# A hybrid block with 32 experts on one core: routing from unnormalised rows, two weight units sent ahead of the first gather, and a prologue by halves of the tokens

**Profiler page.** The page is one execution under the profiler, slowest core; times in us unless marked ns, Lnnn a source line. Parts: engine busy times, 40 slices in busy tenths (PEclk is TensorE's granted clock), DMA queues, the critical chain, the costliest instruction groups (busy, mean ns, idle before and its releaser), DMA issues.

```text
span 1916.3 us, 27160 instructions
## 1 busy us (share of the span) xinstructions
PE 1808.8 (94%) x9348; PEld 1388.5 (72%) x9348; DVE 1609.5 (84%) x1542; ACT 1155.8 (60%) x884; POOL 217.6 (11%) x175
## 2 busy tenths in 40 slices
PE   4999999999789949999999999999999999999993
PEld 4989998989658836777777777777777777777761
DVE  4589888988877567998998998998998998988974
ACT  4544555554343136777777777777777777777751
POOL 1000000000000020121121121121121121121110
PEclk8999999999999969999999999999999999999997
DMA  3322222222233178999999999999999999999935
GB/s 107 89 78 68 75 75 74 80 67 75 68 115 133 47 268 314 359 370 364 362 366 366 357 372 366 360 360 378 357 363 373 360 367 376 363 367 368 365 115 237
DMA packets 169024, 485.01 MB, mean 253 GB/s; under 512 B 12137, under 2 KB 94057, under 8 KB 135392
## 3 DMA queue, kind: packets, MB, share of 16 engines
q1 hardware_dynamic: 161248, 465.71, 66.5%
q0 software_dynamic: 7744, 18.89, 2.9%
HBM read 476.16 MB, written 16.78 MB: 257 GB/s over the span
## 4 chain that ended last, share of the span: by engine, by line
PE 92%; DVE 3%; DMA 2%; ACT 2%; issue 1%; SPq 0%; POOL 0%; POOLq 0%; ACTq 0%; DVEq 0%
PE ps L556 19%; PE ps L787 18%; PE ps L789 18%; PE ps L788 18%; PE ps L657 4%; PE ps L519 3%; PE ps L570 2%; PE ps L797 2%; DMA chosen_outputs<-y_rows 1%; PE ps L714 1%; PE ps L812 1%; PE ps L716 1%; PE ps L715 1%; DMA param_rows<-in_lb_logits_dram 1%; PE ps L680 0%
## 5 line engine op out<-in xcount | busy, mean ns | idle before, releaser
L1551 DVE TENSOR_TENSOR weights_lo<-raw_weights,weights_hi 128x2048 fp32r<-128x2048 f32 x384 | 870.9, 2288 | 110.6 <-ACT weights_hi L1063 110.4
L1063 ACT ACTIVATE weights_hi<-raw_weights 128x2048 fp32r<-128x2048 f32 x384 | 736.1, 1918 | 283.1 <-PE ps L789 283.1
L787 PE MATMUL ps<-weights_hi,expert_rows_t_hi 128*96 128x512 f32 x1024 | 403.9, 394 | 0.0
L789 PE MATMUL ps<-weights_hi,expert_rows_t_lo 128*96 128x512 f32 x1024 | 401.8, 392 | 0.0
L788 PE MATMUL ps<-weights_lo,expert_rows_t_hi 128*96 128x512 f32 x1024 | 401.7, 392 | 0.0
L789 PEld LDWEIGHTS ps<-weights_hi,expert_rows_t_lo 128*96 128x96 f32 x1024 | 165.5, 162 | 70.8
L556 PE MATMUL ps<-u_hi,mixer_weights_hi 128*128 128x264 f32 (+1 forms) x768 | 211.2, 329 | 5.6 <-DVE mixer_weights_lo L1309 5.6
L787 PEld LDWEIGHTS ps<-weights_hi,expert_rows_t_hi 128*96 128x96 f32 x1024 | 165.8, 162 | 68.7
L788 PEld LDWEIGHTS ps<-weights_lo,expert_rows_t_hi 128*96 128x96 f32 x1024 | 165.7, 162 | 68.6
L556 PE MATMUL ps<-u_lo,mixer_weights_hi 128*128 128x264 f32 (+1 forms) x768 | 205.9, 322 | 0.0
L556 PE MATMUL ps<-u_hi,mixer_weights_lo 128*128 128x264 f32 (+1 forms) x768 | 205.4, 322 | 0.0
(11 more groups left out here) (259 smaller groups left out, 2159.7 us busy)
## 6 DMA issues: line engine op xcount, KB each, us to landing
raw_weights<-in_w_gate_up_dram SPq DMA_DIRECT2D x256, 1024.0 KB, 7.0
raw_weights<-in_w_down_dram SPq DMA_DIRECT2D x128, 1024.0 KB, 7.1
mixer_weights<-in_w_in_dram SPq DMA_DIRECT2D x64, 512.0 KB, 4.1
mixer_weights<-in_w_rnn_out_dram SPq DMA_DIRECT2D x8, 512.0 KB, 3.8
w_o_half<-in_w_o_dram SPq DMA_DIRECT2D x2, 2048.0 KB, 8.8
mixer_weights<-in_w_conv_out_dram SPq DMA_DIRECT2D x8, 512.0 KB, 3.7
chosen_outputs<-y_rows SPq DMA_DIRECT2D x4, 1024.0 KB, 12.9
chosen_outputs<-y_rows SPq DMA_DIRECT2D x2, 2048.0 KB, 14.3
```

What stands on the lines that cost most here:

```text
L787: mm(out, lhsT=hi[:, k, 0:SLOTS], rhs=w_hi[:, s % SPL, w], start=False, stop=False)
L789: return mm(out, lhsT=lo[:, k, 0:SLOTS], rhs=w_hi[:, s % SPL, w], start=False, stop=stop)
L1063: A(w_hi[:, s % SPL, :], raw[s % RAW][:], ACT.Copy).then_inc(sem("hi_done"), 1)
L1551: TT(w_lo[s % RAW][:], raw[s % RAW][:], w_hi[:, s % SPL, :].bitcast(F32), ALU.subtract).then_inc(sem("lo_done"), 1)
```

**Old kernel.**

| | before |
|---|---|
| time, median of 3 (lowest to highest) | 1918.96 us (1918.78 to 1924.3) |
| profiled execution: time, span | 1918.07 us, 1916.3 us |
| busy: PE, DVE, ACT, POOL | 1808.8, 1609.5, 1155.8, 217.6 us |
| HBM traffic over the span | 257 GB/s |

**Computes.**

```python
u = rmsnorm(h, g_mix); z = u @ w_in                      # 8 column blocks of 1024, all float32
...
h = h + (sigmoid(ga) * a + sigmoid(gb) * r) @ w_o
u = rmsnorm(h, g_ffn)
logits = u @ w_router + b_router                          # 32 experts
top_val, top_idx = lax.top_k(logits, 4)
gates = softmax(top_val)
# for each expert e, for the rows that chose it:
gu = u_rows @ w_gu[e] + b_gu[e]                           # 1024 -> 2048
hdn = (clip(up) + 1) * (min(gate, 7) * sigmoid(1.702 * gate))
y = hdn @ w_dn[e] + b_dn[e]
# weighted sum over the four chosen experts, added to h, then a last rmsnorm
```

**Patch.** Prologue: the parameter rows are sent before token tiles 2 and 3, which follow the first weight unit; the taps go in two pieces; the tiles are handled in the order 0, 1, meta, 2, 3; the reciprocals and the scaling of tiles 0 and 1 stay on VectorE, the other three scalings go to ScalarE; a small square root is issued first on ScalarE; the first weight unit is split between the tiles' splits, and its matmuls run first over the first 264 tokens, then over the rest.

Routing: the router's weights are multiplied by the gain once, TensorE transposes the unnormalised rows in halves (copied out by ScalarE and VectorE), and the logits are scaled by each row's inverse root as they are read. Ranks are taken for the four choices of a row, so a one-hot is 4 x 96 instead of 32 x 128, and four matmuls for each tile build the table; the ranks and counts of the last tile are summed over the first three tiles early. The gates, the largest count and the remainder of the biases move behind the table and the first gather. The indices of the first four gathers and last four scatters are no longer copied. The store of the last normalised tile follows GpSimd's clearing of buffers.

Weights of the experts: units 0 to 3 are sent before the first gather, units 4 onward wait until it has landed; before, eight were sent and two more once the logits were done. ScalarE splits units 0 and 1 during the routing, a small sigmoid is issued there, and in expert 0 the sigmoid comes before the split of the next rows.

```diff
+        ROW_TILES = (0, 1, NT, 2, 3)
+
+        def turned_bank(i):
+            return 4 if i % 2 == 0 else 2
...
-            for r, src in ((0, w_dw[0]), (R_BDW, b_dw), (R_GMIX, g_mix), (R_LNG, ln_g),
+            sp.dma_start(m_sb[0:META, :], meta_tokens).then_inc(x_landed[NT], 16)
+
+            for r, src in ((0, w_dw[0, 0:16]), (16, w_dw[0, 16:TAPS]), (R_BDW, b_dw), (R_GMIX, g_mix), (R_LNG, ln_g),
                            (R_LNB, ln_b), (R_BCO, b_conv_out), (R_GON, g_onorm), (R_LB, lb_logits)):
                 n = src.shape[0]
                 sp.dma_start(rows[r:r + n, :], src).then_inc(sem("rows_landed"), 16)
-            load_x(2)
-            load_x(3)
-            sp.dma_start(m_sb[0:META, :], meta_tokens).then_inc(x_landed[NT], 16)
...
             for u in range(NU):
                 load_mixer(u, u, w_in_d[:, :, UNITS[u] * D:UNITS[u] * D + P])
+                if u == 0:
+                    load_x(2)
+                    load_x(3)
...
-            for u in range(2, 8):
+            for u in range(2, 4):
                 load_unit(u, u, gu_src(0, u))
-            sp.wait_ge(sem("logits_done"), NT)
+            sp.wait_ge(sem("gathered"), 16)
+            for u in range(4, GU_U):
+                load_unit(u, u, gu_src(0, u))
             for u in range(2):
                 load_unit(GU_U + u, GU_U + u, gu_src(1, u))
-
             sp.wait_ge(sem("bias_lo"), 1)
-            sp.wait_ge(sem("gathered"), 16)
...
+            def store_rows(i):
                 pool.wait_ge(sem("u2_ready"), i + 1)
                 g.dma_start(u2_dram[i * P:(i + 1) * P, :], u2[:, i, :]).then_inc(sem("u2_stored"), 16)
-            pool.wait_ge(sem("u2_stored"), 16 * NT)
-            g.engine_nop().then_inc(sem("u2_kept"), 1)
-
+
+            for i in range(NT - 1):
+                store_rows(i)
             pool.wait_ge(sem("wo_done"), 2 * NT)
...
             pool.wait_ge(sem("bias_padded"), 2)
-
-            def gather(e, n):
+            store_rows(NT - 1)
+            pool.wait_ge(sem("u2_stored"), 16 * NT)
+            g.engine_nop().then_inc(sem("u2_kept"), 1)
+
+            def gather_rows(rows_at):
+                g.indirect_dma_start(out=xe[0:SLOTS, :], out_offset=None, in_=u2_dram[:, :],
+                                     in_offset=bass.IndirectOffsetOnAxis(ap=rows_at, axis=0),
+                                     bounds_check=SEQ - 1, oob_is_err=False).then_inc(sem("gathered"), 16)
...
                 for e in range(4):
                     wait_alone(pool, sem("x_turned"), base + e)
-                    gather(e, base + e)
+                    gather_rows(gath_i[0:SLOTS, e:e + 1])
+                    if isinstance(r, int) and e == 0:
+                        g.engine_nop().then_inc(sem("first_gather_sent"), 1)
                 with pool.Fori(2, E - 2) as e:
...
             pe.wait_ge(sem("c_ident"), 2)
-            pe.wait_ge(sem("rows_landed"), 16 * 8)
+            def turn_row_tile(p):
+                i = ROW_TILES[p]
+                pe.wait_ge(sem("x_normed" if p < 2 else "x_scaled"), p + 1 if p < 2 else p - 1)
+                if i < NT:
+                    if i >= 2:
+                        pe.wait_ge(sem("u_ready"), i - 1)
+                    for k in range(KD):
+                        last = tr(ps[:, turned_bank(i) + k // 4, (k % 4) * P:(k % 4 + 1) * P], x_sb[:, i, k * P:(k + 1) * P])
+                else:
+                    for k in range(KD):
+                        last = tr(ps[:, 6, k * META:(k + 1) * META], m_sb[0:META, k * P:(k + 1) * P])
+                last.then_inc(sem("x_t"), 1)
+
+            turn_row_tile(0)
+            pe.wait_ge(sem("rows_landed"), 16 * 9)
...
+            for p in range(1, NT + 1):
+                turn_row_tile(p)
...
-            pe.wait_ge(sem("u_lo_ready"), NT + 1)
-            for u in range(NU):
+            def first_unit():
+
+                pe.wait_ge(sem("mixer_lo"), 1)
+                for c in range(2):
+                    pe.wait_ge(sem("u_lo_ready"), 3 if c == 0 else NT + 1)
+                    tok = slice(c * HALF, (c + 1) * HALF)
+                    for k in range(KD):
+                        mm(Z[0][:, c, 0:HALF], lhsT=wm_hi[0][:, k, :], rhs=u_hi[:, k, tok], start=k == 0, stop=False)
+                        mm(Z[0][:, c, 0:HALF], lhsT=wm_hi[0][:, k, :], rhs=u_lo[:, k, tok], start=False, stop=False)
+                        last = mm(Z[0][:, c, 0:HALF], lhsT=wm_lo[0][:, k, :], rhs=u_hi[:, k, tok],
+                                  start=False, stop=k == KD - 1)
+                last.then_inc(sem("unit_done"), 1)
+
+            first_unit()
+            for u in range(1, NU):
...
+            def turn_rows(i, c):
+
+                pe.wait_ge(sem("h_ready"), 2 * i + c + 1)
+                pe.wait_ge(sem("ht_out"), 2 * i)
+                for k in range(4 * c, 4 * c + 4):
+                    last = tr(ps[:, 4 + c, (k % 4) * P:(k % 4 + 1) * P], h_sb[:, i, k * P:(k + 1) * P])
+                last.then_inc(sem("h_rows_turned"), 1)
...
+            def last_ranks(tiles):
+
+                pe.wait_ge(sem("members_ready"), tiles[-1] + 1)
+                pe.wait_ge(sem("h_ready"), 2 * NT - 2)
+                for j in tiles:
+                    last = mm(ps[:, 0, 0:E], lhsT=(tri if j == NT - 1 else ones)[:], rhs=member[:, j, :],
+                              start=j == 0, stop=j == NT - 1)
+                if NT - 1 in tiles:
+                    last.then_inc(sem("ranks_done"), 1)
+                for j in tiles:
+                    last = mm(ps[:, 1, 0:E], lhsT=ones[:], rhs=member[:, j, :], start=j == 0, stop=j == NT - 1)
+                if NT - 1 in tiles:
+                    last.then_inc(sem("ranks_done"), 1)
+
+            def table_tile(i):
+                for k in range(TOPK):
+                    last = mm(ps[0:SLOTS, 6, 0:E], lhsT=slot_oh[:, i, k, :], rhs=aval[:, i, k, :],
+                              start=i == 0 and k == 0, stop=i == NT - 1 and k == TOPK - 1)
+                return last
...
-            turn_u2(NT - 1)
+            turn_rows(NT - 1, 0)
+            last_ranks(range(NT - 1))
+            turn_rows(NT - 1, 1)
             route_logits(NT - 1)
-            route_ranks(NT - 1)
+            for i in range(NT - 1):
+                pe.wait_ge(sem("slots_ready"), i + 1)
+                table_tile(i)
+            last_ranks([NT - 1])
 
             def table(r):
 
-                pe.wait_ge(sem("slots_ready"), r + 1)
-                for e in range(E):
-                    for i in range(NT):
-                        last = mm(ps[:, 7, e:e + 1], lhsT=slot_ohs[i][:, e, :], rhs=aval[:, i, e:e + 1],
-                                  start=i == 0, stop=i == NT - 1)
+                pe.wait_ge(sem("slots_ready"), NT + r)
+                for i in range(NT - 1 if isinstance(r, int) else 0, NT):
+                    last = table_tile(i)
...
+                pe.wait_ge(sem("count_ready"), 1)
                 gate_up(base, unit, 0)
...
-                    act.wait_ge(sem("ss_ready"), i)
...
-                act.wait_ge(sem("ss_ready"), i + 1)
-                root(n, i)
...
+                A(rstd[0:n, i:i + 1], ss[0:n, i:i + 1], ACT.Sqrt, bias=eps_rms[0:n, :]).then_inc(sem("x_root"), 1)
+
+            def u_high(p):
+                i = ROW_TILES[p]
+                t = slice(META + i * P, META + (i + 1) * P) if i < NT else slice(0, META)
+                act.wait_ge(sem("u_ready"), p + 1)
+                A(u_hi[:, :, t], u_fm[:, :, t], ACT.Copy).then_inc(sem("u_hi_ready"), 1)
+
+            def first_weights_hi(k):
+                act.wait_ge(w_landed[k], 16)
+                A(wm_hi[k][:], wm[k][:], ACT.Copy).then_inc(sem("mixer_hi"), 1)
+
+            act.wait_ge(sem("c_eps"), 1)
+            A(ss[:, NT + 1:NT + 2], eps_rms[:], ACT.Sqrt)
+            act.wait_ge(sem("c_rows"), 1)
+            def scaled_by_act(p):
+                i, n = ROW_TILES[p], P if ROW_TILES[p] < NT else META
+                t = x_sb[:, i, :] if i < NT else m_sb[0:META, :]
+                act.wait_ge(sem("x_rstd"), p + 1)
+                A(t, t, ACT.Copy, scale=rstd[0:n, i:i + 1]).then_inc(sem("x_scaled"), 1)
+
+            mean_root(0)
+            mean_root(1)
+            mean_root(2)
+            scaled_by_act(2)
+            mean_root(3)
+            u_high(0)
+            scaled_by_act(3)
+            mean_root(4)
+            u_high(1)
+            scaled_by_act(4)
+            u_high(2)
+            first_weights_hi(0)
+            u_high(3)
+            u_high(4)
 
...
+            def split_hi(landed, n, s, first=False):
+                act.wait_ge(raw_landed[s % RAW], landed)
+                if not first:
+                    act.wait_ge(sem("unit_used"), n - SPL + 1)
+                A(w_hi[:, s % SPL, :], raw[s % RAW][:], ACT.Copy).then_inc(sem("hi_done"), 1)
+
+            def turned_half(i):
+                act.wait_ge(sem("h_rows_turned"), 2 * i + 1)
+                if i >= 2:
```

(200 more changed lines are left out.)

106 lines of the change are left out of this document (35 added, 71 removed).

**Outcome.** Change in run time: -1.6%.

| | before | changed |
|---|---|---|
| time, median (lowest to highest) | 1918.87 us (1915.76 to 1924.3) | 1890.07 us (1887.44 to 1891.94) |
| ratio, 95% interval | | 0.9841 (0.9826 to 0.9857) |
| profiled span | 1916.3 us | 1888.3 us |
| busy: PE, DVE, ACT, POOL | 1808.8, 1609.5, 1155.8, 217.6 us | 1806.1, 1590.9, 1160.4, 205.8 us |

The changed kernel is 28.8 us faster. TensorE's work is 2.7 us less, so some 25 of the 28.0 us between the two spans were its idle time. Four marks in both traces say where they lay: the end of the first projection unit (ScalarE's read of it), the loads of the biases (sent when the last output projection is done), the first expert matmul, and ScalarE's last read of an expert's output.

The account below looks back on a forecast made before the run. TensorE was taken as the limit between the two touched stretches, busy 300.0 of 300 and 1105.5 of 1120 us. Prologue 12, routing 17 and sigmoid 2 make 31 us, less 1 for lost overlap: 1889 us, between 1879 and 1901.

Parts of the forecast that it names:

- Routing, forecast 17 us: Last logits to first expert matmul: a shorter chain brings the first expert matmul from 710.46 to near 693.5, 17 us less.
- two slot one-hots: Routing chain: 4.40 us on them falls to about 0.5 us, with 384 elements a row instead of 4096.
- the bias remainder: Routing chain ahead of the gather: its 3.35 us leave the chain, part of the 11.5 us.
- GpSimd's index copy: Routing chain ahead of the gather: its 4.30 us leave the chain, part of the 11.5 us.
- the transposes and the table: Routing: unnormalised rows drop a 1.3 us scaling and half a 1.2 us copy, 128 table matmuls become 16; 4 to 5 us.
- The last store as the new bound: Routing: the last store of normalised rows, landed at 683.95, should be no later; the gather lands near 689.
- The weights held back: Expert 0: units 4 on start after the gather, arriving every 2.9 us against 2.8 us use; four in hand just hold.
- a risk that the experts would starve: Rival: ten units (29 us) not sent ahead starve experts, prologue still waits for parameter rows; about 1928 us, slower chance 0.02.
- Prologue, forecast 12 us (8 to 15): Start to end of the first projection unit: it ends near 29 instead of 42, about 12 us less.
- the second half of the tokens: Prologue: the second token half is ready near 25, so the first projection unit ends near 29.
- The sigmoid's table, forecast 2 us: Behind expert 0: loading the sigmoid's table early saves about 2 us.
- lost overlap: Whole kernel: 1 us taken off the 31 us sum of gains.

**Why the prediction was right, and where its parts were not.**

The prediction was 1889 us, from 31 us less 1; the kernel takes 1890.07, 28.8 us less. The main cause of the measured gain is the routing stage, where the time from the last output projection to the first expert matmul fell from 39.31 to 21.09 us (18.2 us); the second is the prologue, whose first projection unit ends at 31.01 instead of 42.34 us (11.3 us). With the old prologue put back alone the kernel took 1902.48 us, 11.1 us more by the ratios (the difference of the two kernels' ratios to the kernel before, times its 1918.87 us), so the two add: nothing between them takes the earlier start back, and the middle took 628.8 us before and 628.7 now.

**Routing, forecast 17 us, measured 18.2.** The forecast took off two slot one-hots, the bias remainder and GpSimd's index copy, 11.5 us together, and 4 to 5 us for the transposes and the table. These parts make 15.5 to 16.5, yet 17 went into the sum; no term stands for the rest. One of them did not go as told: the bias remainder does not leave the chain, it moves from the way to the gather to the way beside it (673.92 to 677.27), where it ends level with the gathered rows and costs next to nothing. The traces split the way to the gather like this: up to the read of the last logits 10.46 to 5.71 us (4.8 less), from there to the table 15.59 to 5.06 (10.5 less), from the table to the gather 5.52 to 2.25 (3.3 less). In the first part lies a gain that was not in the sum: the last 16 logit matmuls took 3.62 us before and 2.13 now. Before, TensorE waited 3.79 us ahead of the last transposes and 1.37 us right ahead of these matmuls, and ran them at a granted clock of 0.50, the lower of its two levels (1.2 GHz). Now the early counts and transposes stand in between, its wait is 0.78 us, and the granted clock is 0.89 from 663.0 to 665.5. That the shorter waits kept the clock up is read from these rows; no run tries it. Of the copy, the cause is settled. It took 4.29 us before, beside two of VectorE's remainders (4.48 us). Put back into the changed kernel beside a 3.35 us remainder it took 2.65 us and ended with it; put back with VectorE idle it took 0.18 us. This is what the Trainium skill states (SBUF — State Buffer, "Who interferes with whom"): VectorE and GpSimd share a port pair that one of them holds for its whole instruction, and a VectorE instruction with two SBUF inputs contends with a GpSimd instruction that reads SBUF. The trace agrees.

**The last store as the new bound.** The forecast named the last store of normalised rows as the next bound on the gather, and it is so: the table is ready at 670.52, the store's wait ends at 671.96, the gather leaves at 672.77. About 1.4 us of the shorter chain are not paid out. Behind the gather a second bound lies almost level: VectorE, held until the gather is sent, needs 3.35 us for the bias remainder and 2.29 us for the first weights' remainder, and is done at 679.49, when the high part of the gathered rows has been ready for 0.06 us. With the store forecast to be no later, the gather's rows were expected 18 us behind the bias loads; they came after 17.3.

**The weights held back, a step that was mis-sized.** The forecast treated the units no longer sent ahead only as a risk that the experts would starve, and took the gather's duration of 4.08 us as a constant. It also miscounted them: it spoke of ten units and 29 us of transfer, but ten were sent ahead before and four still are, so six fall away, 17 us at its own 2.9 us a unit. The risk did not come true: no wait for a weight unit is in the trace, with four units in hand. But the order is worth a third of the routing gain. With the old sending order put back alone, ten units ahead of the gather, the gather took 8.52 us instead of 4.24, at a DMA share of 1.02, the first expert matmul came 5.55 us later, and the kernel took 1896.28 us, 6.9 us more by the ratios. In the kernel before, the new order alone gave a ratio of 0.9998 (0.9983 to 1.0013), because there the gather left 32 us behind the last projection, when the ten units had landed (DMA share 0.00 from 699 to 702 us, and 0.25 under the gather). A shorter chain of instructions and fewer bytes ahead are thus not two gains: the second exists only with the first, and without it 5.5 us of the first are lost to traffic. The Trainium skill states (DMA: Bandwidth & Descriptors, "Queues, rings and completion order") that each DMA engine takes packets from its queues in turn; the trace shows the doubled gather, not the order of packets.

**Prologue, forecast 12 us (8 to 15), measured 11.3.** The parameter rows, said to come near 12, were transposed at 8.65, over 3 us early. That gave nothing more, because the chain then hung on token tile 2, landed at 11.53, and on ScalarE behind it up to 19.52. The first weights' remainder, said to be ready at 20, was at 20.77. The step that missed is the second half of the tokens: forecast ready near 25, it was ready at 27.75, and the unit ended at 31.0, not 29. The two last tiles each go VectorE, ScalarE, VectorE in turn, 3.5 us a tile, where VectorE's two operations alone are 2.4 us. The forecast gives no working for its 25; two tiles of 2.4 us behind its 20 would make it. The half-token start is the smaller part: with the first unit waiting for all tokens the kernel took 1893.91 us, 4.2 us more by the ratios, and the unit ended 5.15 us later. In three other profiled kernels with the same prologue it ended at 30.76, 31.00 and 32.22, so such differences are good to about 1.5 us. The other 6.2 us come from the earlier parameter rows (read out at 9.76 instead of 15.49 us), the scalings on ScalarE and the order of the splits; no run tells these apart. Of the rows, the Trainium skill (DMA: Bandwidth & Descriptors, "Why a DMA increments its semaphore by 16 and not by 1") states that a copy is spread over the largest number of engines up to 16 that divides the slowest dimension of both its sides. By that rule 31 rows of taps go to one engine, and 16 and 15 rows to 16 and 15 engines; whether this or the place ahead of the token tiles brought the rows forward was not tried.

**The sigmoid's table, forecast 2 us, measured nothing.** The forecast was that loading the sigmoid's table early would save 2 us behind expert 0. The step that failed: the 1.28 us table load in front of the sigmoid was on the chain there, but another path ended with it. It is gone now, and TensorE's wait fell only from 4.6 to 4.3 us; from expert 0's first matmul to expert 1's it is 30.31 us, and was 30.08. VectorE has its own chain: the up half's clamp (1.21 us) and the remainder of the next rows (0.95 us) stand ahead of the gate product, which begins at 709.79 though the sigmoid was done at 707.24. The kernel before shows that there was little to gain; VectorE reached the gate product only 0.17 us before the sigmoid was done:

```profile
739.18 1.22 DVE L1578 SCALAR_TENSOR_TENSOR gate_act<-ps,gate_sigmoid 96x1024 f32<-96x1024 f32 x1 [0.17 <-ACT gate_sigmoid L1077]
```

**Given back, forecast 1 us for lost overlap, measured 1.6.** Half of it lies in the experts and half in the last stage. The 0.8 us in the experts cannot be told from noise: over the eight profiled kernels that stage took 1157.3 to 1158.8 us, and the middle, which no edit touches, 625.9 to 630.2; what moves them is open. The 0.8 us in the last stage belong to the change. The same 8 combining matmuls, first before and then now:

```profile
1896.21 3.71 PE ps L865 x8
```

```profile
1866.64 5.30 PE ps L927 x8
```

They took 3.71 us in both profiled kernels with the old routing, and 5.21 to 5.41 in all six with the new one; the whole stage took 48.6 and 48.7 us against 49.4 to 49.6. The granted clock was 1.00 under them before, and now 0.50 in their first 2.4 us. TensorE's waits ahead of the last two groups of these matmuls were 0.73 and 2.86 us before, and 1.88 and 2.97 now. Which part of the change brings this was not tried.

That the sum came within 1.1 us of the measured time rests in part on errors that cancel: 2 us for the sigmoid that were not there, 0.7 too much for the prologue, 0.6 too little given back, and 1.2 too little for the routing. The routing's 18.2 us in turn hold a part that the forecast never counted, the 5.5 us of traffic kept off the gather.

**What to carry to other kernels.**

Where a chain of small operations ends in a small DMA, look at what else the DMA engines will carry at the new time of that DMA, not at the old one: a shorter chain can run it into traffic that it used to miss, and bulk loads that need not land first are better sent behind it. A GpSimd instruction that takes far longer than its size beside a two-input VectorE instruction may be waiting for VectorE, as the index copy was here; drop it, or hold VectorE for that moment, and then look where the held work lands: here it became half of a tie behind the gather. Before an instruction is taken off one engine's path into a wait, read the other engines' paths into the same wait.

**What the hardware showed that was not expected.**

The issue of an indirect gather on GpSimd takes longer beside VectorE too: 1.03 us with VectorE idle, 2.35 us when it began 0.85 us into a 2.28 us remainder of weights, and 2.65 us for the second gather of the kernel with the index copy and VectorE held, which began 0.51 us into such a remainder.

With the first unit run over all tokens at once, TensorE waited 7.5 us and its matmuls of 264 columns then came every 0.22 us for 4.5 us and every 0.12 us after that. With the half-token start the slower pace lasted 2.4 us, and behind the 2.67 us wait in the middle of the unit it did not come back. The profile gives a granted clock of 1.00 for all of these stretches; in the kernel before, the same matmuls came every 0.22 us at a granted clock of 0.50 (34 to 37 us). So in the prologue of the changed kernels the granted clock does not show this slower pace.
